# Gated linear attention inside a two-layer decoder trunk: merges of a triangular inverse by head, masked matrices in two buffers, a new order on VectorE, z products moved to the last pair

## The diff under test

T, Z and X are made in two parts, by head: each level's products go to four PSUM banks, and ScalarE and VectorE work on 256 columns at a time. The masked matrix of a level alternates between two buffers and is made one level ahead. VectorE holds a convolution back until after "full" where one stands ahead of it (`conv_later`). The beta factors go into a step of their own ("beta"), and the sums of squares and the scaling of the outputs go into steps between the next pair's merges ("o_sum", "o_scale"). The third pair gets fewer z products between its steps and the last pair gets the rest; the outputs' order follows the halves of the weights. In the first expert stage, two of the eight transposes of the first token half come last.

```diff
-OUT_BANKS = (0, 1, 4, 6)
+OUT_BANKS = (0, 4, 1, 6)
+HALF_BANKS = (4, 7)
+FULL_BANKS = (5, 2)
...
+    def merge(pair, level, mid, behind, silu=0):
+        plan.append(("half", pair, level))
+        if silu:
+            plan.append(("silu", silu, 0))
+        fill(mid)
+        plan.append(("full", pair, level))
+        if level == 1:
+            plan.append(("flip_a", pair, 0))
+        if pair and level < 5:
+            plan.append((("o_sum", "o_scale")[level // 3], pair - 1, (level - 1) % 2))
+        fill(behind)
...
     for pair in range(pairs - 1):
-        for level in range(1, len(LEVELS)):
-            plan.append(("half", pair, level))
-            if level == 5:
-                plan.append(("silu", pair + 1, 0))
-                fill(8)
-            fill(2)
-            if level == 1:
-                plan.append(("flip_a", pair, 0))
-            plan.append(("full", pair, level))
-            fill(2)
-            if level == 4:
-                fill_to(6 * (pair + 2))
-        fill(0)
+        wide = pair == pairs - 2
+        for level in range(1, 5):
+            merge(pair, level, 2, 2)
+        fill_to(6 * (pair + 2))
+        merge(pair, 5, 4 if wide else 10, 1 if wide else 2, silu=pair + 1)
+        merge(pair, 6, 1 if wide else 2, 1 if wide else 2)
         plan.append(("new0", pair, 0))
         plan.append(("norm", pair + 1, 0))
         for name in ("state", "read", "new1", "out"):
-            fill(2)
+            fill(1 if wide else 2)
             plan.append((name, pair, 0))
-        fill(1)
+            if name == "new1":
+                plan.append(("beta", pair + 1, 0))
+        fill(0 if wide else 1)
         plan.append(("gram", pair + 1, 0))
-        fill(4)
+        fill(2 if wide else 4)
         plan.append(("flip", pair + 1, 0))
-        fill(4)
+        fill(2 if wide else 4)
 
     pair = pairs - 1
...
-    for level in range(1, len(LEVELS) - 1):
-        plan.append(("half", pair, level))
-        fill(1)
-        if level == 1:
-            plan.append(("flip_a", pair, 0))
-        plan.append(("full", pair, level))
-        fill(1)
-        if level == 2:
-            fill_to(3 * NH + 2)
-            plan.append(("silu_z", 0, 0))
-            fill(3)
+    merge(pair, 1, 0, 1)
+    merge(pair, 2, 0, 1)
+    plan.append(("half", pair, 3))
+    fill_to(3 * NH + 2)
+    plan.append(("silu_z", 0, 0))
+    fill(4)
+    plan.append(("full", pair, 3))
+    plan.append(("o_scale", pair - 1, 0))
+    fill(1)
+    plan.append(("gate", 0, 0))
+    merge(pair, 4, 0, 1)
+    plan.append(("gate", 1, 0))
+    merge(pair, 5, 0, 1)
     fill_to(tiles)
     plan.append(("turn", 0, 0))
-    plan.append(("half", pair, len(LEVELS) - 1))
-    outputs((0, 0), (0, 1))
+    plan.append(("silu_z", 1, 0))
+    plan.append(("half", pair, 6))
+    outputs((0, 0), (0, 2))
     plan.append(("turn", 1, 0))
...
+def conv_later(plan):
+    order, held = [], None
+    for at, item in enumerate(plan):
+        name, j, k = item
+        if name == "mm" and (k < KT - 1 or j >= 3 * NH):
+            continue
+        if name == "mm":
+            if held:
+                order.append(held)
+            ahead = [n for n, i, level in plan[at:plan.index(("mm", j + 1, KT - 1))]]
+            held = item if "full" in ahead else None
+            if not held:
+                order.append(item)
+            continue
+        order.append(item)
+        if held and name == "full":
+            order.append(held)
+            held = None
+    return order
...
+        def lm_mats(level):
+            return (Dm, LMm)[level % 2]
...
                 elif name == "half":
-                    act.wait_ge(sem("half_done"), n + 1)
-                    if level < 6:
-                        act.activation(Xm.rearrange("p u n -> p (u n)"), bank[4][:, :], ACT.Copy
-                                       ).then_inc(sem("X_ready"), 1)
+                    for g in range(2):
+                        act.wait_ge(sem("half_done"), 2 * n + g + 1)
+                        us, part = slice(2 * g, 2 * g + 2), bank[HALF_BANKS[g]][:, 0:256]
+                        if level < 6:
+                            act.activation(Xm[:, us], part.rearrange("p (u n) -> p u n", u=2), ACT.Copy
+                                           ).then_inc(sem("X_ready"), 1)
...
-            for name, pair, level in plan:
+            for name, pair, level in conv_later(plan):
...
                 elif name == "full":
                     if level < 6:
-                        dve.wait_ge(sem("fullT_done"), 5 * pair + level)
-                        dve.wait_ge(sem("T_ready"), n)
-                        dve.tensor_tensor(Tm.rearrange(flat), bank[5][:, :], Tm.rearrange(flat), ALU.add
-                                          ).then_inc(sem("T_ready"), 1)
+                        for g in range(2):
+                            part = Tm[:, 2 * g:2 * g + 2].rearrange(flat)
+                            dve.wait_ge(sem("fullT_done"), 10 * pair + 2 * level - 1 + g)
+                            dve.wait_ge(sem("T_ready"), T_made(pair, level - 1, g))
+                            dve.tensor_tensor(part, bank[FULL_BANKS[g]][:, 0:256], part, ALU.add
+                                              ).then_inc(sem("T_ready"), 1)
...
+                    if level < 4:
+                        dve.wait_ge(sem("half_done"), 2 * n)
+                        next_lm(level + 2)
...
+                elif name == "o_sum":
+                    i = level
                     dve.wait_ge(sem("o_out"), pair + 1)
-                    for i in range(2):
-                        for c in range(TT):
-                            o = o_tok[:, c, 2 * pair + i, :]
-                            ins = dve.tensor_tensor_reduce(Xm[:, 2 * i + c, :], o, o, 1.0, 0.0, ALU.mult, ALU.add,
-                                                           o_sum[:, pair, c, i:i + 1])
+                    for c in range(TT):
+                        o, u = o_tok[:, c, 2 * pair + i, :], 2 * i + c
+                        ins = dve.tensor_tensor_reduce(sq[:, P * u:P * u + P], o, o, 1.0, 0.0, ALU.mult, ALU.add,
+                                                       o_sum[:, pair, c, i:i + 1])
                     ins.then_inc(sem("o_sums"), 1)
```

More of the change, by code:

```diff
@@ L76, in gdn_plan, with outputs @@
     pairs = NH // 2
+    def outputs(*items):
+        plan.extend(("w_out", p, q) for p, q in items)
+    def merge(pair, level, mid, behind, silu=0):
[9 more added lines that the diff above has]
+        fill(behind)
     fill(8)
@@ L86, in gdn_plan @@
     plan.append(("norm", 0, 0))
+    plan.append(("beta", 0, 0))
     fill(8)
@@ L108, in gdn_plan @@
         for name in ("state", "read", "new1", "out"):
-            fill(2)
+            fill(1 if wide else 2)
             plan.append((name, pair, 0))
-        fill(1)
+            if name == "new1":
+                plan.append(("beta", pair + 1, 0))
+        fill(0 if wide else 1)
         plan.append(("gram", pair + 1, 0))
-        fill(4)
+        fill(2 if wide else 4)
         plan.append(("flip", pair + 1, 0))
-        fill(4)
+        fill(2 if wide else 4)
     pair = pairs - 1
-    def outputs(*items):
-        plan.extend(("w_out", p, q) for p, q in items)
-    for level in range(1, len(LEVELS) - 1):
-        plan.append(("half", pair, level))
-        fill(1)
-        if level == 1:
-            plan.append(("flip_a", pair, 0))
-        plan.append(("full", pair, level))
-        fill(1)
-        if level == 2:
-            fill_to(3 * NH + 2)
-            plan.append(("silu_z", 0, 0))
-            fill(3)
+    merge(pair, 1, 0, 1)
[11 more added lines that the diff above has]
+    merge(pair, 5, 0, 1)
     fill_to(tiles)
     plan.append(("turn", 0, 0))
-    plan.append(("half", pair, len(LEVELS) - 1))
-    outputs((0, 0), (0, 1))
+    plan.append(("silu_z", 1, 0))
+    plan.append(("half", pair, 6))
+    outputs((0, 0), (0, 2))
     plan.append(("turn", 1, 0))
-    plan.append(("full", pair, len(LEVELS) - 1))
-    plan.append(("silu_z", 1, 0))
-    outputs((1, 0), (1, 1))
+    plan.append(("full", pair, 6))
+    plan.append(("gate", 2, 0))
+    outputs((1, 0), (1, 2))
     plan.append(("new0", pair, 0))
     plan.append(("turn", 2, 0))
-    outputs((0, 2))
+    outputs((2, 0))
     plan.append(("state", pair, 0))
-    outputs((1, 2), (2, 0))
+    outputs((2, 2), (0, 1))
     plan.append(("read", pair, 0))
+    outputs((1, 1))
+    plan.append(("new1", pair, 0))
     outputs((2, 1))
-    plan.append(("new1", pair, 0))
-    outputs((2, 2))
     plan.append(("out", pair, 0))
+    for name in ("o_sum", "o_scale"):
+        for i in range(2):
+            plan.append((name, pair, i))
+    plan.append(("gate", pair, 0))
     outputs((0, 3), (1, 3), (2, 3))
@@ L388, in yoco_kernel, with T_made, Z_made, z_bank @@
         over_g = scr[:, 512:1024].rearrange("p (f t) -> p f t", f=2)
+        def lm_mats(level):
+            return (Dm, LMm)[level % 2]
```

(125 more changed lines are left out.)

10 lines of the change are left out of this document (9 added, 1 removed).

## The computation

```python
def chunk_gated_delta_rule(q, k, v, g, beta):        # 8 heads, chunks of 64 of 256 tokens
    ...
    lmat = jnp.where(strict, jnp.einsum("bhncd,bhnsd->bhncs", k_beta, k) * decay, 0.0)
    tmat = lax.linalg.triangular_solve(eye + lmat, eye, left_side=True, lower=True, unit_diagonal=True)
    u = jnp.einsum("bhncs,bhnse->bhnce", tmat, v_beta)
    w = jnp.einsum("bhncs,bhnsd->bhncd", tmat, k_beta * jnp.exp(g)[..., None])
    attn_qk = jnp.where(incl, jnp.einsum("bhncd,bhnsd->bhncs", q, k) * decay, 0.0)
    ...                                              # the state goes from chunk to chunk

def gated_deltanet(xn, w_in, conv_w, a_log, dt_bias, o_norm, w_out):
    proj = xn @ w_in
    qkv = jax.nn.silu(causal_depthwise_conv(proj[..., :GDN_QKV_DIM], conv_w))
    z = proj[..., GDN_QKV_DIM:GDN_QKV_DIM + GDN_VALUE_DIM]
    ...
    o = chunk_gated_delta_rule(q, k, v, g, beta)
    o = o * lax.rsqrt(jnp.mean(o * o, axis=-1, keepdims=True) + NORM_EPS) * o_norm
    o = o * jax.nn.silu(z)
    return o @ w_out
```

## The kernel as it stood

| what | value |
|---|---|
| time, median of 3 runs | 946.01 us (942.25 to 947.27) |
| profiled execution: its own time | 947.41 us |
| profiled execution: its span in the trace | 945.7 us |
| TensorE busy | 894.1 us (95%) |
| VectorE busy, ScalarE busy | 376.7 us (40%), 275.8 us (29%) |
| chain that ended last, share of TensorE | 84% |
| TensorE busy from 30 to 180 us, in five stretches of 30 us | 27.91, 27.36, 26.82, 28.13, 26.46 us |
| one part of the input weights (1,024 KB), issue to landing | 11.7 us |

### One profiled run, no edit

How to read it: one execution, slowest core, us unless ns; L and a number is a source line. 1 busy time by engine, 2 the same in 40 slices (tenths; PEclk the granted TensorE clock), 3 DMA queues, 4 the chain that set the end, 5 groups by cost and what they waited for, 6 DMA issues and landing times.

```text
span 945.7 us, 13714 instructions
## 1 busy us (share of the span) xinstructions
PE 894.1 (95%) x5081; PEld 563.1 (60%) x5081; DVE 376.7 (40%) x855; ACT 275.8 (29%) x543; POOL 81.3 (9%) x161
## 2 busy tenths in 40 slices
PE   8999898997999999999997989999999999999887
PEld 5787777655556555555553568874665555555533
DVE  3573747427247332333323330361653223332233
ACT  3423233423125222222222223560532222222221
POOL 6000000000010111010100000130010101101000
PEclk9998999999999999999999999999999999999999
DMA  9825200322067999999999973200479999999921
GB/s 315 303 66 178 77 14 1 144 90 89 1 246 286 422 421 421 420 422 421 422 421 369 421 292 132 102 2 0 178 313 421 420 421 420 422 422 422 410 86 44
DMA packets 60148, 247.68 MB, mean 262 GB/s; under 512 B 10720, under 2 KB 19648, under 8 KB 35392
## 3 DMA queue, kind: packets, MB, share of 16 engines
q1 hardware_dynamic: 60096, 246.98, 65.4%
HBM read 245.92 MB, written 1.05 MB: 261 GB/s over the span
## 4 chain that ended last, share of the span: by engine, by line
PE 84%; DVE 7%; ACT 5%; issue 2%; POOL 1%; DMA 0%; DVEq 0%; POOLq 0%; SPq 0%; ACTq 0%
PE bank L1373 24%; PE bank L1395 12%; PE bank L982 12%; PE bank L1406 7%; PE bank L1012 5%; PE bank L1263 3%; PE bank L1179 2%; PE bank L1025 2%; PE bank L1104 2%; PE bank L1117 2%; PE bank L1339 2%; PE bank L1381 1%; DVE moe_w L1582 1%; PE bank L1214 1%; PE bank L1222 1%
## 5 line engine op out<-in xcount | busy, mean ns | idle before, releaser
L1373 PE MATMUL bank<-moe_w,scr 128*64 128x256 f32 x1344 | 152.9, 381 | 0.0
L1373 PEld LDWEIGHTS bank<-moe_w,scr 128*64 128x64 f32 x1344 | 95.8, 137 | 60.1 <-issue 18.3
L1012 PE MATMUL bank<-xT,wring 128*128 128x256 f32 x384 | 98.3, 399 | 0.3 <-DVE moe_w L1582 0.3
L1923 DVE TENSOR_TENSOR scr<-bank,scr 64x256 f32<-64x256 f32 x64 | 27.0, 422 | 169.9 <-ACT scr L859 90.6
L1931 DVE SCALAR_TENSOR_TENSOR xh_part<-bank,row_w,xh_part 128x512 fp32r<-128x512 f32 x64 | 48.0, 751 | 106.2 <-PE bank L1406 68.9
L1395 PE MATMUL bank<-moe_w,scr 128*64 128x512 f32 x352 | 84.3, 599 | 4.5 <-DVE xh_part L1931 3.2
L982 PE MATMUL bank<-wring,xT 128*128 128x512 f32 (+2 forms) x224 | 83.5, 533 | 0.6 <-ACT xT L654 0.5
L859 ACT ACTIVATE scr<-bank 64x256 f32<-64x256 f32 x64 | 24.2, 378 | 202.2 <-PE bank L1373 202.1
L1406 PE MATMUL bank<-xh_part 128*128 128x512 f32 x256 | 76.2, 419 | 3.6 <-DVE xh_part L1931 3.6
L1012 PEld LDWEIGHTS bank<-xT,wring 128*128 128x128 f32 x384 | 72.5, 201 | 9.9 <-issue 1.1
L879 ACT ACTIVATE xh_part<-bank,row_w 128x512 fp32r<-128x512 f32 x64 | 44.0, 688 | 115.7 <-PE bank L1395 96.0
(11 more groups left out here) (305 smaller groups left out, 1109.8 us busy)
## 6 DMA issues: line engine op xcount, KB each, us to landing
moe_w<-in_moe_w_gate_dram SPq DMA_DIRECT2D x44, 1024.0 KB, 16.2
moe_w<-in_moe_w_up_dram SPq DMA_DIRECT2D x44, 1024.0 KB, 18.3
moe_w<-in_moe_w_down_dram SPq DMA_DIRECT2D x44, 1024.0 KB, 21.5
wring<-in_moe_w_gate_dram SPq DMA_DIRECT2D x20, 1024.0 KB, 17.1
wring<-in_moe_w_up_dram SPq DMA_DIRECT2D x20, 1024.0 KB, 19.3
xT<-in_moe_w_down_dram SPq DMA_DIRECT2D x10, 1024.0 KB, 20.6
wring<-in_moe_w_down_dram SPq DMA_DIRECT2D x10, 1024.0 KB, 22.6
wring<-in_gdn_w_in_dram SPq DMA_DIRECT2D x8, 1024.0 KB, 11.7
```

The lines of the kernel that those rows point to most:

```text
L1012: ins = pe.matmul(bank[j % 2][:, 0:T], chunk(source)[:, k, col:col + P], xT[:, k, :], start=(k == 0), stop=(k == KT - 1))
L1373: ins = pe.matmul(bank[4 + x][o:o + 64, 0:FE], rows, w[:, a, k, :], start=(k == 0), stop=(k == KT - 1), skip_group_check=True)
```

## Measured

The edit saved 2.7% of the run time.

| | before | after |
|---|---|---|
| time, median | 946.64 us (942.25 to 947.85, 4 runs) | 919.99 us (917.55 to 922.25, 4 runs) |
| ratio | | 0.9731, 95% interval 0.9696 to 0.9766 |
| span of the profiled execution | 945.7 us | 920.6 us |
| TensorE busy | 894.1 us (95%) | 885.1 us (96%) |
| VectorE, ScalarE busy | 376.7, 275.8 us | 377.8, 279.3 us |

The kernel is faster by 26.7 us.

The account below looks back on a forecast made before the run. The prediction took TensorE to bound the kernel around the change. Waits of 15 us plus clock of 5 us minus 2 us of cost gave 18 us, so 946 - 18 = 928 us, range 920 to 938 us.

Parts of the forecast that it names:

- That TensorE's waits bound the stage and the gain would reach the end: Between 25 and 250 us TensorE is nearly always busy; the expert layer starts after this stage, so 946 - 18 = 928 us.
- The waits, put at 15 us: TensorE's visible waits between 25 and 250 us, 17.3 us in all, of which 15 us were to go.
- the 4.8 us for VectorE's matrix L: TensorE's wait in front of L1089 for L; work moved off VectorE's path from "out" to "gram" was to remove all 4.8 us.
- the 3.3 us in front of the sixth level's product: TensorE's wait at L1107 for VectorE's sum into T; holding convolutions until after "full" was to remove all 3.3 us.
- the 9.2 us of the other merges for T and X: Remaining waits, 6.1 us at L1104 and 3.1 us at L1117; merges by two heads and kept z products were to remove 7.
- The clock, put at 5 us: Low clock in four stretches from 60 to 180 us lost 8.7 us; shorter waits were to give back 5 us.
- The 2 us given back: Cost of 2 us from halved instructions on VectorE and ScalarE and fewer fillers in the third pair.
- only the visible waits and the low clock could give time back: The change removes no matrix product, so on TensorE only the 17.3 us of waits and the low clock could yield time.
- The way to the other side: Output weights' second half lands late, VectorE sets the pace: 6 us new waiting, 952 us; slower by over 0.5% given 0.04.
- the sum of 18 us: The whole predicted gain: 15 us of waits plus 5 us of clock minus 2 us of cost.

## Afterwards

### Why the prediction was right in direction and cause, and short by a third in size

**Main cause.** The gain is 26.7 us and comes from the mixer, where TensorE sets the pace: in the profiled executions the mixer ended 27.9 us earlier. TensorE's idle time between 30 us and the mixer's end fell from 21.9 to 6.2 us. With it went the waits of 1.7 to 2.6 us behind which the granted clock had fallen, and so 8.5 us of low clock, and its busy time shrank by 3.7 us beyond the clock's part. No single part of the diff did it. Undone one at a time in the changed kernel, the moved sums and beta factors were worth 9.8 us, the merges by head 5.4 us, the held-back convolutions 4.1 us and the z products of the last pair 3.0 us, 22.3 us in all. In the kernel before, the moved sums and beta factors alone gave 9.3 us. The other 4.4 us are in part the overlap of the parts: merges and convolutions undone together cost 13.3 us where alone they cost 9.5. The second buffer of masked matrices, the new banks and the two later transposes of the expert stage were never undone alone; what they are worth is not shown.

**That TensorE's waits bound the stage and the gain would reach the end** was right. The span was 25.1 us shorter; behind the start of the expert stage the kernel kept its length to within 1.1 us in 656.

**The waits, put at 15 us,** measured 15.7 us of idle time. Point by point: the 4.8 us for VectorE's matrix L, taken in full, and the 3.3 us in front of the sixth level's product for the sum into T, also taken in full, vanished. Of the 9.2 us of the other merges for T and X, taken as 7, none is left in the list of the profile, with a new wait of 0.9 us for the transposed matrix.

**The clock, put at 5 us, was mis-sized for the mixer**: all 8.5 us came back there in the profiled execution, where I had doubted that every fall hung on a long wait. The runs bear the link out as a frequent one, not a rule. From 30 us on, over the profiled executions of all eight kernels, 11 waits of 1.7 us or more occurred in the mixer, and behind 8 of them the clock fell, at 1.7 to 3.4 us each. Behind the shorter ones (up to 1.6 us) it never did in that stage. With the convolutions back in order, for example, waits of 1.2 us left it at 1.00. A profiled execution is one of several, though. An estimate for every run, its span times one minus its mean granted clock, gives 10.3 to 18.9 us lost to the low clock over the whole kernel before (15 runs, mean 14.7) and 5.5 to 13.8 us after the change (4 runs, mean 9.2). Over the whole kernel that is 5.5 us less, near the term of 5 us, as the falls behind the mixer come and go too.

**The 2 us given back did not show as such.** VectorE and ScalarE did become busier by the halved instructions: the sum into T took 40 x 423 ns instead of 20 x 688 ns, the copy of X 40 x 385 ns instead of 20 x 598 ns, about 3 us more on each engine. It was off TensorE's path. On the contrary, a term missing from the sum went the other way. Of the 12.2 us by which the busy time shrank, 3.7 us are not the clock's. Most of them belong to the halves: with the merges undivided in the changed kernel, TensorE was busy for 3.1 us more up to the last output products, at full clock in both. In one level there a "half" group took 1.13 us and a "full" group 0.98 us, by halves 0.89 us each: the first weight load began 0.11 us after VectorE's sum had ended and only 0.03 us before the last projection product was over, where by halves it began 0.38 us before that product's end. The Trainium skill says in "TensorE: Matmul & The Clock Gate", under "Step-by-step: what each phase is for", that a weight load can be pulled ahead of products that are still running. This trace agrees: the load ran under the projection product once its operands were ready in time. So the prediction's claim that only the visible waits and the low clock could give time back missed the part of a wait that the profile counts as busy.

**What took back 2.8 us** was not foreseen: at the start of the expert stage the clock fell for longer in the profiled run (0.78 against 0.87 over that stretch, 1.7 us), and 1.1 us went in the rest. How far this belongs to the change is not shown. The way from the first transposes to the router products took 14.4 us before, 16.0 us after the change, and 14.4 us again with the merges undivided, whose code there is that of the changed kernel.

**The way to the other side did not happen.** The prediction named a late second half of the output weights. The output products waited 1.4 us in all, for ScalarE's copy of the transposed outputs, never for a transfer.

The measured 919.99 us lies at the very bottom of the range of 920 to 938 us. By the profiled executions the sum of 18 us was short because its clock term was 3.5 us too small for the mixer, the 3.7 us of other busy time missing, its waits 0.7 us too small and its 2 us of cost too large: together the 27.9 us of the mixer, of which 2.8 us were given back behind it.

### What to carry to other kernels

A wait on TensorE can cost more than its length: price those of about 2 us with the low clock that followed most of them here, and remove the longest first. Expect part of a wait to hide in busy time: look at when the first weight load begins. Work that an engine does between a result and the step that others wait for (here sums for an output needed much later) is worth moving even when that engine is mostly idle on average (VectorE 40% busy here, 9.3 to 9.8 us gained). When a chain goes back and forth between engines, halving each step helps twice, in the wait and in the start of the next group, as long as the halved instructions' added time (here 0.16 us for each instruction split in two on VectorE and 0.17 us on ScalarE) lies off the path.

### What the runs showed of the hardware that was not expected

- The clock falls are not fixed to a wait. Waits of 1.7 us stood at the same two places in the kernel before, in the one with merges undivided and convolutions in order, and in the one with the sums moved alone. The clock fell behind both in the first, only the second in the next, and only the first in the last. With the sums and beta factors put back, a wait of 2.1 us followed by one of 1.6 us left it alone. What decides stays open.
- In all kernels but one (merges undivided and convolutions in order, at 1.00 there up to 285 us) the clock also fell behind the first transposes of the expert stage (0.52 and 0.50 in two stretches of 3 us after the change), where TensorE's waits had been no longer than 0.7 us. The last pair of the kernel before stood still for 7.6 us in pieces of at most 0.9 us and kept its full clock.
- A group of eight product records (four products of 128x128) took TensorE 0.89 us when its first weight load ran under the product ahead of it. It took 1.13 us when the load began only as that product ended, and up to 1.17 us behind the visible waits of the last pair of the kernel before. The profile counts the difference as busy time.
